# A fused decoder block on eight cores: another order of loads, norms and scaling at the head

**Profiler page.** One profiled execution on the slowest core, in us unless ns is written; L12 is line 12 of the kernel. 1 busy time (PEld: TensorE's weight loads), 2 busy tenths in 40 slices (PEclk: granted clock), 3 DMA queues, 4 the chain that ended last, 5 costly groups with the idle time before them and its releaser, 6 DMA issues.

```text
span 476.5 us, 7205 instructions; the slowest of 8 cores (470.3 to 476.5 us)
## 1 busy us (share of the span) xinstructions
PE 400.8 (84%) x2296; PEld 196.8 (41%) x2296; DVE 277.1 (58%) x393; ACT 167.8 (35%) x266; POOL 140.9 (30%) x202
## 2 busy tenths in 40 slices
PE   0079768778999998986999998989999996999960
PEld 0066244334444444432444444434444443444420
DVE  3074978869566735787566636994536357422342
ACT  3365244422474425113474425222333331322120
POOL 5102502431335422112355222221414432232221
PEclk9998979998999999998999999998999999999995
DMA  8999699997014000253030000345000003500022
GB/s 162 234 238 207 99 163 214 169 170 135 33 31 148 1 0 1 90 171 139 1 141 37 0 2 1 132 133 178 1 1 1 1 2 132 205 17 1 0 88 88
DMA packets 18115, 42.50 MB, mean 89 GB/s; under 512 B 1312, under 2 KB 5920, under 8 KB 18080
## 3 DMA queue, kind: packets, MB, share of 16 engines
q0 software_dynamic: 11312, 21.63, 22.8%
q1 hardware_dynamic: 6768, 20.43, 13.8%
HBM read 46.90 MB, written 8.39 MB: 116 GB/s over the span
## 4 chain that ended last, share of the span: by engine, by line
PE 61%; DVE 15%; DMA 8%; issue 8%; ACT 3%; POOL 3%; DVEq 0%; ACTq 0%; POOLq 0%; SPq 0%
PE ps L525 34%; PE ps L637 6%; PE ps L626 6%; PE ps L658 5%; PE ps L537 5%; DMA sb_ro<-x_c 3%; DMA sb_xa<-x_c 3%; PE ps L586 3%; DMA out_c<-sb_ro 2%; DVE sb_qkf L800 2%; DVE sb_t L796 2%; DVE sb_t L798 2%; DVE sb_ro L915 1%; ACT sb_sg L751 1%; PE ps L602 1%
## 5 line engine op out<-in xcount | busy, mean ns | idle before, releaser
L525 PE MATMUL ps<-sb_hT,sb_w_in 128*128 128x512 bf16 (+1 forms) x968 | 221.9, 382 | 10.6 <-DVE sb_qkf L800 8.1
L525 PEld LDWEIGHTS ps<-sb_hT,sb_w_in 128*128 128x128 bf16 x968 | 93.8, 101 | 118.9 <-issue 21.3
L491 POOL TENSOR_TENSOR sb_mT<-sb_sg 128x512 bf16<-128x512 f32 x32 | 42.4, 1324 | 136.7 <-DVE sb_sg L899 136.7
L658 PE MATMUL ps<-sb_w_out,sb_mT 128*128 128x512 bf16 x256 | 58.3, 379 | 3.9 <-DVE sb_ro L906 2.5
L895 DVE SCALAR_TENSOR_TENSOR sb_sg<-sb_sg,ps 128x512 f32<-128x512 f32 x32 | 21.9, 684 | 49.4 <-PE ps L626 49.4
L537 PE MATMUL ps<-sb_w_in,sb_hT 128*128 128x128 bf16 (+1 forms) x264 | 41.6, 306 | 7.2 <-DVE sb_hT L777 6.0
L738 ACT ACTIVATE sb_sg<-ps 128x512 f32<-128x512 f32 x32 | 19.1, 596 | 79.7 <-POOL sb_mT L491 64.6
L869 DVE TENSOR_TENSOR sb_PT<-sb_PT,sb_msk 128x1024 bf16<-128x1024 bf16 x32 | 26.8, 837 | 31.9 <-ACT sb_PT L724 31.9
L724 ACT ACTIVATE sb_PT<-ps 128x1024 bf16<-128x1024 f32 x32 | 32.7, 1021 | 14.0 <-PE ps L586 13.7
L658 PEld LDWEIGHTS ps<-sb_w_out,sb_mT 128*128 128x128 bf16 x256 | 24.4, 98 | 31.2 <-issue 4.0
L550 PE MATMUL ps<-sb_idb,sb_xs 128*128 128x128 bf16 x136 | 12.5, 250 | 27.7 <-ACT sb_xs L693 26.5
(11 more groups left out here) (79 smaller groups left out, 439.8 us busy)
## 6 DMA issues: line engine op xcount, KB each, us to landing
sb_xa<-x_c SPq DMA_DIRECT2D x16, 512.0 KB, 6.6
sb_ro<-x_c SPq DMA_DIRECT2D x16, 512.0 KB, 5.9
out_c<-sb_ro POOLq DMA_DIRECT2D x12, 512.0 KB, 3.0
sb_w_in<-w_in_l POOLq DMA_DIRECT2D x2, 2048.0 KB, 41.2
sb_w_in<-w_in_l POOLq DMA_DIRECT2D x3, 1024.0 KB, 45.7
sb_w_out<-w_out_l POOLq DMA_DIRECT2D x1, 2048.0 KB, 57.8
out_c<-sb_xa POOLq DMA_DIRECT2D x4, 512.0 KB, 3.4
sb_w_out<-w_puT_l POOLq DMA_DIRECT2D x1, 1024.0 KB, 25.3
```

The costliest lines, as they stand in the source:

```text
L491: e.tensor_tensor(out=mT[:, st[2], :], in0=sg0[:, :], in1=sg1[:, :], op=ALU.add).then_inc(sem("pool_m"), 1)
L525: mm = e.matmul(bank(bankof[st], n), lhsT=w_in[:, kc, c0:c0 + 128], rhs=hT[s % 2][:, kc, 0:n], start=(kc == 0), stop=(kc == 7))
L658: mm = e.matmul(bank(y + h), lhsT=mT[:, kc, t * 128:(t + 1) * 128], rhs=w_out[:, kc, h * 512:(h + 1) * 512], start=(kc == 0), stop=(kc == 7))
```

**Starting point.**

| what | value |
|---|---|
| time, three runs | 480.25 us median (478.32 to 493.95) |
| the profiled execution: its own time, its span on the slowest core | 478.33 us, 476.5 us |
| spans of the eight cores | 470.3 to 476.5 us |
| TensorE matmuls busy | 400.8 us (84%) |
| VectorE, ScalarE, GpSimd busy | 277.1, 167.8, 140.9 us |
| DMA, mean over the span | 89 GB/s, 42.50 MB |
| halo tile of x (512 KB), issue to landing | 3.6 us, issued at 1.06 us |
| queue of GpSimd, queue of SyncE: share of 16 engines | 22.8%, 13.8% |

**Computes.**

```python
h = rms_norm(x, norm_gain)                       # over the 1024 channels
pool_u, pool_z, q, k, v, attn_z, gate_logits = split(h @ w_in, SPLIT_POINTS)
pooled = causal_multiscale_pool(pool_u)          # trailing windows 2, 4, 8, 16, minus the token
pooled = einsum('bsgc,gcd->bsgd', pooled, pool_w) * pool_scale
pool_branch = (pooled * silu(pool_z)) @ w_branch_pool
q, k = apply_rope(q), apply_rope(k)              # 8 query heads, 2 key heads of 64
o = sliding_window_gqa_with_sinks(q, k, v, attn_sinks)     # window 128
attn_branch = (o * silu(attn_z)) @ w_branch_attn
gates = sigmoid(gate_logits)                     # two gates of 1024 channels
x = x + (gates[0] * pool_branch + gates[1] * attn_branch) @ w_out
return rms_norm(x, final_gain)
```

**Change tried.** The head gets a plan of its own (`head`, `b0`). SyncE loads slab 0's four tiles first, the halo after them, and slab 1's x only once the weights of Z have landed. GpSimd issues the weights of keys and values after the norm of slab 0's third tile, those of the queries after the fourth, and all others but the output's after the halo's norm. The tiles of slab 0 and the halo are scaled on VectorE (CPV), one by one. The folding steps are all ScalarE's. Z, PZ and the other PU chunks of slab 0 go into its attention, and slab 1's norms, transposes and values run beside it from its second tile on. The norm statistics have eight places instead of four, and the halo's x lies in a part of mT.

```diff
-    pl.add("SQ", HALO, 0)
-    pl.add("CP", HALO, 0)
-    norm_tile(HALO, 0)
-    pl.add("WMID")
-    g1 = a1(1)
-    drive([chain(a1(0), a2(0))], g1)
-    pl.add("WLATE")
-    drive([b(0), g1], on_qfree=a2(1))
+    head()
+    gb = b0()
+    for _ in range(4):
+        next(gb)
+    drive([gb, a1(1)], on_qfree=a2(1))
...
+    def head():
+
+        for t in range(NT):
+            pl.add("SQ", 0, t)
+            pl.add("CPV", 0, t)
+            if t > 0:
+                chunk("TR", 0, t - 1)
+            if t > 1:
+                chunk("V", 0, t - 2)
+        pl.add("SQ", HALO, 0)
+        pl.add("CPV", HALO, 0)
+        chunk("TR", 0, 3)
+        chunk("V", 0, 2)
+        chunk("QK", 0, 4)
+        chunk("TR", HALO, 0)
+        chunk("V", 0, 3)
+        chunk("QK", HALO, 4)
+        chunk("V", HALO, 0)
+        for c in range(4):
+            chunk("QK", 0, c)
+        for kc in range(8):
+            chunk("FA", 0, kc)
+        for g in range(4):
+            chunk("HP", HALO, g)
+        chunk("PU", 0, 0)
+
+    def b0():
+
+        for t in range(NT):
+            pl.give(pl.two("S", 0, t, 0))
+            chunk("Z", 0, t)
+            if t > 0:
+                chunk("FT", 0, t - 1)
+                if t > 1:
+                    pl.add("PF", 0, t - 1)
+            yield
+            pl.give(pl.two("S", 0, t, 1))
+            if t == 0:
+                pl.add("PF", 0, 0)
+            else:
+                pz(0, t - 1)
+                chunk("PU", 0, t)
+                if t == 1:
+                    pl.add("WOUT")
+            yield ("qfree" if t == 3 else None)
+            pv = pl.two("PV", 0, t, 0)
+            yield
+            pl.add("PV1", 0, t)
+            pl.add("FD", 0, t)
+            pl.give(pv)
+            yield
+        chunk("FT", 0, 3)
+        pl.add("PF", 0, 3)
+        yield
+        pz(0, 3)
         yield
...
             @block.sync
             def _(e):
-                e.dma_start(out=xa[0][:, :], in_=x_h[:, :]).then_inc(sem("x0"), 16)
...
+                load_x(("LX", 0, 0))
                 e.dma_start(out=cst[:, :], in_=cst_d[:, :]).then_inc(sem("cst"), 16)
                 e.dma_start(out=qf[:, 0:128], in_=id_d[:, :]).then_inc(sem("id"), 16)
-                e.dma_start(out=tf[:, 0:512], in_=msk_d[:, :]).then_inc(sem("msk"), 16)
+                for t in range(1, NT):
+                    load_x(("LX", 0, t))
+                tables(0)
+                load_x(("LX", HALO, 0))
                 e.dma_start(out=csh, in_=cos_d[:, 0:128]).then_inc(sem("csh"), 16)
                 e.dma_start(out=snh, in_=sin_d[:, 0:128]).then_inc(sem("snh"), 16)
+                e.dma_start(out=sz[:, :], in_=msk_d[:, :]).then_inc(sem("msk"), 16)
+                e.wait_ge(sem("w_z"), 16)
...
             @block.gpsimd
...
-                wcols(C_K, 256, "kv")
-                wload(pw, pw_d[:, :, :], "pw")
-                wload(puT, puT_d[:, :, :], "puT")
-                wcols(C_Q, 512, "q")
-                wcols(C_Z, 512, "z")
                 e.wait_ge(sem("cst"), 16)
                 for st in pl.steps:
                     k, s = st[0], (st[1] if len(st) > 1 else None)
                     if k == "SQ":
                         rstd(stat[st], "act_ss", nth[st])
...
+                        if st == ("SQ", 0, 2):
+                            wcols(C_K, 256, "kv")
+                        elif st == ("SQ", 0, 3):
+                            wcols(C_Q, 512, "q")
+                        elif st == ("SQ", HALO, 0):
+                            wload(pw, pw_d[:, :, :], "pw")
+                            wload(puT, puT_d[:, :, :], "puT")
+                            wcols(C_Z, 512, "z")
+                            wcols(C_PZ, 512, "pz")
+                            wload(w_bp[:, :, :], w_bp_d[:, :, :], "bp")
+                            wload(w_ba[:, :, :], w_ba_d[:, :, :], "ba")
+                            wcols(C_G0, 1024, "g0")
+                            wcols(C_G1, 1024, "g1")
+                    elif k == "WOUT":
+                        e.wait_ge(sem("pe_fa"), 8)
                         wload(w_out[:, :, :], w_out_d[:, :, :], "out")
...
             @block.vector
...
+                    if k == "CPV":
+                        x = ("LX",) + st[1:]
+                        n = xs_no[st[1:]]
+                        j = stat[("SQ",) + st[1:]]
+                        e.wait_ge(sem("pool_rstd"), j + 1)
+                        if n >= 2:
+                            e.wait_ge(sem("pe_hT"), n - 1)
+                        e.tensor_scalar(out=xs[n % 2][:, :], in0=xbuf[xslot[x]][:, :], scalar1=st_rs[:, j % NST:j % NST + 1],
+                                        scalar2=None, op0=ALU.mult).then_inc(sem("dve_xs"), 1)
...
-                    elif k == "FB":
-                        e.wait_ge(sem("pe_fb"), nth[st])
-                        e.tensor_copy(out=w_in[:, st[2], C_PU:C_PU + 512],
-                                      in_=bank(bankof[st])).then_inc(sem("dve_fold"), 1)
```

More of the change, by code:

```diff
@@ L23 @@
 HALO = -1
+NST = 8
 class Plan:
@@ L89, in chunk @@
         pl.give(pl.one(*st))
-    def norm_tile(s, t):
-        chunk("TR", s, t)
     def a1(s):
-        head = s <= 1
         for t in range(2):
@@ L98, in a1 @@
             pl.add("SQ", s, t)
[L99 to L102, removed]
         pl.add("CP", s, 0)
@@ L107, in a1 @@
         for t in range(NT):
-            norm_tile(s, t)
-            if t + 2 < NT and not head:
+            chunk("TR", s, t)
+            if t + 2 < NT:
                 pl.add("LX", s, t + 2)
                 pl.add("SQ", s, t + 2)
-            if s > 0 and 0 < t < 3:
+            if 0 < t < 3:
                 chunk("V", s, t - 1)
@@ L116, in a1 @@
             yield
[L117 to L129, removed]
+        chunk("V", s, 2)
+        yield
         chunk("QK", s, 4)
-        if s > 0:
-            chunk("V", s, 3)
+        chunk("V", s, 3)
         yield
@@ L138, in a2 @@
             chunk("QK", s, c)
-            yield ("pf" if (s == 0 and c == 1) else None)
+            yield
         yield
@@ L325, in build_program @@
         ro = [sb(f"ro{i}", [128, D], F32) for i in range(2)]
-        st_ss = sb("st_ss", [128, 4], F32)
-        st_ms = sb("st_ms", [128, 4], F32)
-        st_rs = sb("st_rs", [128, 4], F32)
+        st_ss = sb("st_ss", [128, NST], F32)
+        st_ms = sb("st_ms", [128, NST], F32)
+        st_rs = sb("st_rs", [128, NST], F32)
         den = sb("den", [128, 8], F32)
@@ L331, in build_program @@
         ps = es.enter_context(nc.psum_tensor("ps", [128, 8 * 512], F32))
-        xbuf = [xa[0], xa[1], ro[0], ro[1]]
+        xhalo = mT[:, 0:4, :].rearrange("p k t -> p (k t)").bitcast(F32)
+        xbuf = [xa[0], xa[1], ro[0], ro[1], xhalo]
         def bank(i, n=512):
@@ L345, in build_program @@
         FREES = {"TR": "dve_hT", "V": "act_v", "QK": "dve_cos", "HP": "dve_hist", "PU": "act_pu",
-                 "PZ": "dve_spz", "FA": "act_fold", "FB": "dve_fold", "Z": "dve_sz", "S": "act_exp", "PV": "dve_go", "FT": "act_goT",
+                 "PZ": "dve_spz", "FA": "act_fold", "Z": "dve_sz", "S": "act_exp", "PV": "dve_go", "FT": "act_goT",
                  "G0": "act_g0", "G1": "act_g1", "BP": "dve_bp", "BA": "dve_ba", "O": "dve_res"}
-        xslot, xload, xprev = {("LX", HALO, 0): 0}, {("LX", HALO, 0): 1}, {}
-        loads, last = [1, 0, 0, 0], [("LX", HALO, 0), None, None, None]
+        xslot = {("LX", HALO, 0): 4, **{("LX", 0, t): t for t in range(NT)}}
+        xload = {st: 1 for st in xslot}
+        xprev = {}
+        loads, last = [1, 1, 1, 1], [("LX", 0, t) for t in range(NT)]
         stores, out_no = [0, 0, 0, 0], {}
-        na = 1
+        na = 0
         for st in pl.steps:
             if st[0] == "LX":
[L358 to L362, removed]
+                i = st[2] if st[1] == 1 else na % 2
+                na += st[1] > 1
             elif st[0] == "LR":
@@ L372, in build_program @@
             last[i] = st
+        xs_no = {}
+        for st in pl.steps:
+            if st[0] == "TR":
+                xs_no[st[1:]] = len(xs_no)
         def tile_no(s, t):
@@ L405, in _ @@
                         i, was = xslot[st], xprev[st]
-                        if was is not None and was[0] == "LX":
+                        if was[0] == "LX" and was[1] == 0:
+                            e.wait_ge(sem("dve_xs"), nth[("CPV",) + was[1:]])
+                        elif was[0] == "LX":
                             e.wait_ge(sem("act_xs"), nth[("CP",) + was[1:]])
-                        elif was is not None:
+                        else:
                             e.wait_ge(sem(f"out{i}"), 16 * out_no[was])
-                        r0 = s * W + st[2] * 128
-                        e.dma_start(out=xbuf[i][:, :], in_=x_c[r0:r0 + 128, :]).then_inc(sem(f"x{i}"), 16)
+                        load_x(st)
+                        if st == ("LX", 1, 3):
+                            e.dma_start(out=fg[:, :], in_=fg_d[:, :]).then_inc(sem("fg"), 16)
```

(54 more changed lines are left out.)

44 lines of the change are left out of this document (22 added, 22 removed).

**Effect.** The edit cost 4.4% of the run time.

The kernel became slower: ratio to the kernel before 1.0439, 95% interval 1.0388 to 1.0491; its profiled execution took 500.13 us (span 498.4) where the one before took 478.33 (span 476.5). The median of its four runs, 509.73 us against 479.54, holds executions in which a die ran at a lower clock; the ratios leave these out, so ratios and profiled executions are compared here.

What follows compares the result with a forecast made beforehand. Up to 61 us the kernel was taken to be bound by TensorE's waits, not its work. First score near 46 instead of 61.17 gains 15 us; 12 of 478.3 kept, likeliest 467 us, range 459 to 475.

Steps and rivals of the forecast that it cites:

- the 15 us: Head, up to slab 0's first score matmul: it would come near 46 us instead of 61.17, a gain of 15 us.
- the 3 us: Beside slab 0's attention: Z and PZ chunks, slab 1's norms and loads moved there; 12 of the 15 us kept.
- let each norm follow as soon as its own tile was there: Head, slab 0: each tile scaled on VectorE once its norm is known; fourth lands near 12 us, transposes near 16.
- Its beginning: Head, slab 0's x sent alone first: fourth tile lands near 12 us and its transposes run near 16.
- idle filler: Slab 1's norms and loads: filler in idle time before, now beside slab 0's attention, so not all 15 us count.
- The way to the other side: GpSimd's weight issues and slab 1's loads collide, ScalarE waits for late x, exponentials wait: 483 us; slower by over 2% 0.04.

**Why the prediction was wrong.**

It forecast 467 us, 12 less than before; measured were 500, at a ratio of 1.0439 to before. Two terms of its sum failed: the 15 us that it expected to gain up to the first score matmul, where slab 0's attention begins (it came 5.9 us later instead), and the 3 us that it set aside for the work moved from there beside the attention (the stretch from first score to slab 0's first gate, the first activation of its G0 chunk, grew by 16.2 us). The main cause is slab 1's norms (squarings, statistics and scalings) beside slab 0's attention: moved there in the kernel before, they cost some 2.4%, or 11 us. ScalarE's hold in the head makes about 1.5%, the attention's new order 0.9%. Every loss lies ahead of slab 0's first gate; the rest of the kernel took 357.0 us, as before (357.2).

- **The first in order of time, about 1.5%: ScalarE held in the head.** The prediction let each norm follow as soon as its own tile was there. But the change put the first value chunk V ahead of the squaring of slab 0's fourth tile in the plan, the order of steps that every engine keeps to. V waits for the keys' weights, which are issued only behind the third tile's norm, at 13.22 us. ScalarE stood for 11.41 us, the fourth tile was squared at 23.75 instead of near 12 and transposed at 27.50, and the key chunk, which needs all four tiles, came at 30.46. With V moved behind the norms, nothing else changed, the transposes came at 17.00 and the key chunk at 24.90, the ratio fell from 1.0439 to 1.0291 and the first score from 67.08 to 60.77 us. The hold also sent the queries' weights out late, at 25.91 us, and left the DMA engines still from 22 to 28 us. No run shows a cost of that: TensorE waited for none of these loads before the first score, and with the keys' and queries' weights issued at the start the hold stayed (8.56 us) and so did most of the loss (1.0397).
- **The main cause: slab 1's norms beside slab 0's attention.** In the kernel before, with slab 1's norms moved there and its transposes, values and keys started a tile of the attention later, the time rose by 2.8%, and the stretch from first score to first gate from 58.1 to 71.1 us. With the norms left in the head and only that later start it rose by 0.4% (58.95 us). So it is the norms: of the 12.1 us between these two stretches TensorE idled 7.5, and was busy 4.6 longer with as many matmuls (306), at a granted clock of 0.83 against 0.91. It waited 6.9 us for ScalarE's scaled tiles with the norms there, and not at all without. In the changed kernel ScalarE, which also has slab 0's exponentials to do, idled 5.09 us for one statistic that stands on GpSimd behind a pooling sum and the issue of a weight load, and TensorE 3.75 behind it. The longest wait in that stretch, 5.04 us for the attention's output behind slab 1's key rotation, is not the norms': with the later start alone it was 5.2 us.
- **What keeps the norms there is the load order.** With V behind the norms and slab 1's norms back in the head the kernel was still at 1.0232, since ScalarE now waited for slab 1's x, which the change issues behind Z's weights, there at 46 to 48 us. With x released by the keys' weights instead it was at 1.0122, so that norms in the head, transposes from the attention's first step on and early x together gave back 1.7%. With slab 0's attention back in its old order too it was at 1.0029, the kernel before within half a per cent. The attention's new order alone makes 0.9%, and all but 0.3 of the 4.4% is accounted for.
- **The first term, the first score at 46 instead of 61 us, failed in its size even without the hold.** Its beginning was right: with V behind the norms the fourth tile was squared at 11.76 (near 12 was forecast) and transposed at 17.00 (16). The keys' weights landed at 22, not 18. The queries' rotations do cost 3.03 us each, but ended at 51.7 and not 41: they stand on VectorE behind the key rotation and the halo's transposed tile, for which TensorE idled 6.00 us, and the sum had no term for these. Folding, halo and first PU took 9.1 us behind that (51.7 to 60.77), not 5. So the head ends at 60.77 where the one before ended at 61.17, with Z and PZ still to do.
- **The second term that failed is the one for slab 1's norms.** They were called idle filler and, with Z and PZ, priced at the 3 us between the 15 gained and the 12 kept. They were filler where they stood, in ScalarE's idle time of the head; beside the attention the norms alone cost some 11 us (2.8% less 0.4, of 479).
- **The way to the other side was named, and mispriced.** The prediction's worst case had ScalarE standing in order while slab 0's exponentials wait, at 483 us, which is still within 2% of before; slower by over 2% had a chance of 0.04. The waiting came about, in the head behind V and in the attention behind slab 1's norms; slab 1's late x itself held nothing in the changed kernel, but did as soon as the norms went back into the head.
- **Nothing was in the sum for the clock.** The same matmuls ahead of the first gate kept TensorE busy 10.3 us longer. A key chunk of eight matmuls took 3.57 us at 30.46 in the changed kernel, at a granted clock of 0.50, and eight matmuls of that shape 1.89 us at 102.18, at 1.00: the two levels, 1.2 and 2.4 GHz. TensorE had idled most of the time before the first of these, 9.36 us at a stretch. About half of the loss is idling (11.9 us), half slower matmuls (10.3).

What stays open: why the old order of the attention is 0.9% better was not taken apart further. The granted clock from first score to first gate was 0.92 with the new order and 1.00 with the old.

**What to carry to other kernels.**

Moving a step in a plan moves it in the order of every engine that takes part in it: before a wait is put into an in-order engine, read what stands behind it there, and which of that the critical chain needs. A queue of loads that stands still shows such a hold, but need not be its price: look at what the bottleneck engine waits for. Work that fills idle time in one stage is not free in the next, where the same engine feeds the critical chain; find out first whether the load it needs can come early enough for it to stay. Price a head by its whole chain (weights, key and halo work, rotations, folding), not by the one wait that shows longest, and look at TensorE's granted clock behind every gap that the change opens.

**What the runs showed of the hardware.**

- Issuing a weight load early beside a stream of x bought little here: the keys' weights (512 KB as written) were issued at 2.10 us and used at 21.27, after a wait for them; issued at 13.22 they were used at 22.42. The queries' weights went out with them in the first case, so it is not the keys' load alone; slab 0's second tile of x was squared at 10.77 us then, and at 8.84 without these loads beside it. The Trainium skill ("DMA: Bandwidth & Descriptors", section "Queues, rings and completion order") says that a DMA engine takes turns between its queues packet by packet; the run agrees in that x still came in while the weights were under way, only later, and shows no more than that.
- The granted clock weighed as much as the waits: 0.82 and 0.84 over the first two stretches after the change, 0.97 and 0.91 before it, 10.3 us for the same matmuls.
